# Second attention's last pair of heads in other PSUM banks, and a reordered tail of the final normalisation

### What is the reference?

```python
def layer_norm(x, g, b):
    mu = jnp.mean(xf, axis=-1, keepdims=True)
    var = jnp.mean(jnp.square(xf - mu), axis=-1, keepdims=True)
    y = (xf - mu) * lax.rsqrt(var + LN_EPS)
    return (y * g.astype(jnp.float32) + b.astype(jnp.float32)).astype(x.dtype)
...
        # stick_breaking_attention: 16 heads of 64, blocks of 128 queries
        z = jnp.einsum('bhqd,bhkd->bhqk', qblk, kh).astype(jnp.float32) * scale
        log_1m = jnp.where(mask, jax.nn.log_sigmoid(-z), 0.0)
        rev = lax.cumsum(log_1m, axis=3, reverse=True)
        log_a = jax.nn.log_sigmoid(z) + (rev - log_1m)
        a = jnp.where(mask, jnp.exp(log_a), 0.0)
        return jnp.einsum('bhqk,bhkd->bhqd', a.astype(vh.dtype), vh)
...
            mix = stick_breaking_attention(q, k_shared, v_shared) @ b_wo[j]
        x = layer_norm(DN_ALPHA * x + mix, ln_mix_g[i], ln_mix_b[i])
        ffn = conv_gated_ffn(x, ffn_w_up[i], ffn_w_gate[i], ffn_conv_w[i], ffn_conv_b[i], ffn_w_down[i])
        ple = jax.nn.sigmoid(x @ ple_w_gate[i]) * (p[i] @ ple_w_proj[i])
        x = layer_norm(DN_ALPHA * x + ffn + ple, ln_ffn_g[i], ln_ffn_b[i])
```

### What was edited?

The values of heads 14 and 15 go to banks 4 and 5 instead of 3 and 7, their matmuls no longer wait for the low parts of heads 12 and 13, and the projection's first seven steps wait for 14 heads instead of 15 (the eighth for 16, as before). At the end ScalarE makes the second half's deviation before the affine of pair (0, 1) instead of after it; the affine of pair (1, 2) goes from ScalarE to VectorE, behind its last scaling; and pair (1, 2) is stored after (1, 3), on a semaphore of its own.

```diff
-        out_ready, out_done = sem("out_ready"), sem("out_done")
+        out_ready, out_low, out_done = sem("out_ready"), sem("out_low"), sem("out_done")
...
+        def value_bank(h):
+
+            return 4 + h % 2 if h >= SB_HEADS - 2 else 4 * (h % 2) + 3
...
-            for n, (h, p) in enumerate(((0, 0), (0, 1), (0, 2), (1, 0), (0, 3), (1, 1), (1, 2), (1, 3))):
-                sp.wait_ge(out_ready, 2 * (n + 1))
+            for n, (h, p) in enumerate(((0, 0), (0, 1), (0, 2), (1, 0), (0, 3), (1, 1), (1, 3), (1, 2))):
+                if (h, p) == (1, 2):
+                    sp.wait_ge(out_low, 2)
+                else:
+                    sp.wait_ge(out_ready, 2 * (n + 1))
                 sp.dma_start(pair(out, p, cols(h)), pair(X, p, cols(h))).then_inc(out_done, 16)
...
             def sb_values(h, kcs):
                 if kcs[0] == 0:
                     pe.wait_ge(a_ready, h + 2)
-                    if h >= 2:
+                    if 2 <= h < SB_HEADS - 2:
                         pe.wait_ge(so_lo, h)
                 for kc in kcs:
                     for u in range(2):
-                        mm = nc.tensor.matmul(PS[u * 64:u * 64 + 64, 4 * u + 3, kc * P:T],
+                        mm = nc.tensor.matmul(PS[u * 64:u * 64 + 64, value_bank(h + u), kc * P:T],
...
-            mixed("wo", ((SYH, SYL), (SYH, SYL)), (so_lo, lambda k: max(2 * k + 2, SB_HEADS - 1)))
+            mixed("wo", ((SYH, SYL), (SYH, SYL)), (so_lo, lambda k: max(2 * k + 2, SB_HEADS - 2)))
...
-                a(SYH[pb:pb + 64, h // 2, :], PS[pb:pb + 64, 4 * (h % 2) + 3, :], ACT.Copy).then_inc(so_hi, 1)
+                a(SYH[pb:pb + 64, h // 2, :], PS[pb:pb + 64, value_bank(h), :], ACT.Copy).then_inc(so_hi, 1)
...
             finished(0, 0)
+            ln_std("down1", 1)
             finished(0, 1)
-            ln_std("down1", 1)
             finished(0, 2)
             finished(1, 0)
             finished(0, 3)
             finished(1, 1)
-            finished(1, 2)
             finished(1, 3)
...
+                dve.wait_ge(lt_ready, 2 * NP * LN_AFTER[stage] + NP + 1)
+                for m in (4, 5):
+                    x = X[:, m, cols(1)]
+                    v.tensor_scalar(x, x, col("out_g", KC + m), col("out_b", KC + m), ALU.mult, ALU.add).then_inc(out_low, 1)
...
-                    v.tensor_tensor(SYL[pb:pb + 64, h // 2, :], PS[pb:pb + 64, 4 * (h % 2) + 3, :],
+                    v.tensor_tensor(SYL[pb:pb + 64, h // 2, :], PS[pb:pb + 64, value_bank(h), :],
                                     SYH[pb:pb + 64, h // 2, :].bitcast(F32), ALU.subtract).then_inc(so_lo, 1)
```

### What did one profiled run look like?

How to read it: one execution, slowest core, us unless ns; L and a number is a source line. 1 busy time by engine, 2 the same in 40 slices (tenths; PEclk the granted TensorE clock), 3 DMA queues, 4 the chain that set the end, 5 groups by cost and what they waited for, 6 DMA issues and landing times.

```text
span 1968.8 us, 23105 instructions
## 1 busy us (share of the span) xinstructions
PE 1898.2 (96%) x9228; PEld 1528.8 (78%) x9228; DVE 1055.3 (54%) x1275; ACT 756.1 (38%) x981; POOL 173.2 (9%) x123
## 2 busy tenths in 40 slices
PE   5999999999999997999999999999999999999997
PEld 4767788877888675888888888788777788888886
DVE  6874342256445788745555533543675545555434
ACT  5533342244334446442323222643673522222223
POOL 5500000000001454110000000200000200000001
PEclk9999999999999998999999999999999999999999
DMA  9211222211222453122222333131102123222321
GB/s 396 86 65 47 86 104 100 92 65 43 75 97 86 131 142 130 65 86 94 98 100 92 107 108 107 65 107 65 43 1 97 65 86 107 87 105 87 125 87 65
DMA packets 31054, 186.48 MB, mean 95 GB/s; under 512 B 3329, under 2 KB 5505, under 8 KB 10498
## 3 DMA queue, kind: packets, MB, share of 16 engines
q1 hardware_dynamic: 29392, 175.96, 26.1%
q10 hardware_dynamic: 1586, 9.44, 1.2%
HBM read 174.64 MB, written 2.10 MB: 90 GB/s over the span
## 4 chain that ended last, share of the span: by engine, by line
PE 90%; ACT 5%; DVE 3%; issue 1%; DMA 1%; POOL 1%; ACTq 0%; DVEq 0%
PE PS L592 25%; PE PS L594 25%; PE PS L593 25%; PE PS L1141 2%; PE PS L660 1%; PE PS L661 1%; PE PS L662 1%; PE PS L1024 1%; PE PS L954 1%; ACT X L1559 1%; DMA RAW<-w 1%; PE PS L973 1%; PE PS L1112 1%; PE PS L1115 1%; ACT WH L1187 1%
## 5 line engine op out<-in xcount | busy, mean ns | idle before, releaser
L592 PE MATMUL PS<-H,WH 128*128 128x512 f32 (+1 forms) x1616 | 623.3, 386 | 25.9 <-POOL L L493 12.2
L594 PE MATMUL PS<-H,WL 128*128 128x512 f32 (+1 forms) x1616 | 616.2, 381 | 0.0
L593 PE MATMUL PS<-L,WH 128*128 128x512 f32 (+1 forms) x1616 | 615.9, 381 | 0.0
L1758 DVE TENSOR_TENSOR WL<-RAW,WH 128x2048 fp32r<-128x2048 f32 x135 | 310.8, 2303 | 267.2 <-ACT WH L1187 262.9
L592 PEld LDWEIGHTS PS<-H,WH 128*128 128x128 f32 x1616 | 304.3, 188 | 97.6 <-POOL L L493 13.7
L1187 ACT ACTIVATE WH<-RAW 128x2048 fp32r<-128x2048 f32 x143 | 272.8, 1909 | 227.3 <-PE PS L594 187.1
L594 PEld LDWEIGHTS PS<-H,WL 128*128 128x128 f32 x1616 | 304.0, 188 | 58.9
L593 PEld LDWEIGHTS PS<-L,WH 128*128 128x128 f32 x1616 | 304.3, 188 | 56.4 <-issue 0.2
L456 POOL TENSOR_TENSOR L<-X,H 128x512 fp32r<-128x512 f32 x32 | 46.7, 1466 | 1294.5 <-ACT H L1561 741.5
L1630 ACT ACTIVATE TT<-TT 128x512 f32<-128x512 f32 x44 | 27.8, 632 | 310.4 <-DVE TT L2443 310.4
L592 PE MATMUL PS<-FH,WH 128*128 128x512 f32 (+1 forms) x376 | 142.8, 380 | 0.0
(11 more groups left out here) (353 smaller groups left out, 2480.4 us busy)
## 6 DMA issues: line engine op xcount, KB each, us to landing
RAW<-w SPq DMA_DIRECT2D x148, 1024.0 KB, 4.9
HS<-HC SPq DMA_DIRECT2D x32, 264.0 KB, 5.0
ADA<-w_ada ACTq DMA_DIRECT2D x4, 1024.0 KB, 24.2
ADA<-w_ada SPq DMA_DIRECT2D x4, 1024.0 KB, 23.0
GA<-w_gate SPq DMA_DIRECT2D x1, 4096.0 KB, 19.3
PWR<-w_ple ACTq DMA_DIRECT2D x2, 1024.0 KB, 4.9
out<-X SPq DMA_DIRECT2D x8, 256.0 KB, 2.1
X<-x_t SPq DMA_DIRECT2D x2, 512.0 KB, 6.4
```

Of the source, the lines that this page charges most:

```text
L592: nc.tensor.matmul(ps, wh, xh, start=start, stop=False, skip_group_check=skip)
L593: nc.tensor.matmul(ps, wh, xl, start=False, stop=False, skip_group_check=skip)
L594: return nc.tensor.matmul(ps, wl, xh, start=False, stop=stop, skip_group_check=skip)
L1758: v.tensor_tensor(WL[:, p], RAW[:, p], WH[:, p].bitcast(F32), ALU.subtract).then_inc(w_lo, 1)
```

### What were the times without the change?

| what | before |
|---|---|
| median of 3 runs | 1968.79 us (1967.88 to 1972.45) |
| profiled execution, its own time | 1970.5 us |
| its span | 1968.8 us |
| TensorE matmul busy | 1898.2 us (96%) |
| VectorE, ScalarE, GpSimd busy | 1055.3, 756.1, 173.2 us |
| granted TensorE clock, mean | 0.996 |
| chain that ended last | PE 90%, ACT 5%, DVE 3%, issue 1%, DMA 1%, POOL 1% |
| sixteenth head's exponential (L1709) | 1478.38 to 1479.62 us |
| store of a pair: time on SyncE's queue, then issue to landing | 0.37 us, 2.1 us |

### Did it help?

Run time stayed within half a per cent, down by 0.2%.

| what | before | after |
|---|---|---|
| median, 13 runs each | 1971.29 us (1967.88 to 1973.49) | 1966.78 us (1964.53 to 1968.47) |
| ratio after to before | | 0.998, 95% interval 0.9973 to 0.9987 |
| span of the profiled execution | 1968.8 us | 1965.1 us |
| TensorE matmul busy | 1898.2 us | 1897.3 us |

The kernel is faster by 0.2%, between 2.6 and 5.3 us by the interval (0.0013 and 0.0027 of 1971.29), which is clear of noise although small. TensorE's busy time hardly moved: idle time went, no work.

What follows compares the result with a forecast made beforehand. The prediction took TensorE to bound both places until its last product, and the vector and scalar engines behind that. Gains of 3.6 + 0.1 = 3.7 us gave 1965.0 us, 8 times in 10 within 1963.4 to 1967.0.

Steps and rivals of the forecast that it cites:

- The attention term: End of second attention: last values start about 1479.85, projection about 1482.25 instead of 1485.88, so TensorE gains 3.6 us.
- The strongest way to be slower: After the attention: projection's second weight slot or a later normalisation comes no sooner, GpSimd's last pair slows; 1970.1 us, chance 0.02.
- The tail term: End of kernel: last affine ends near 1965.8 instead of 1966.2, last issue stays near 1966.3; 0.0 to 0.2 us gained.
- The named danger: End of kernel: VectorE's new affines slow GpSimd's last pair by one 1.26 us operation, moving the last store; slower: chance 0.02.
- The sum: Whole kernel: 3.6 us from the attention plus 0.1 us from the end make 3.7 us, giving 1965.0 us.

Runs made afterwards that it cites:

- tail part alone: The full change with its attention changes undone (old banks, low-part wait and fifteen-head wait back), leaving only the changes at the end: 1971.10 us against 1970.85, ratio 1.000.

### Why the time fell by 0.2%, and where the forecast was off

**The main cause.** The end of the second attention had two holes in TensorE's work, and the change closed both. The values of the last two heads no longer wait for PSUM banks that VectorE is still reading, and the projection no longer waits for a head that its first seven steps don't read. In the trace the stretch from the last sums over keys to the projection fell from 9.12 to 5.26 us. With this part alone the kernel took 1966.29 us against 1970.85, ratio 0.998 (0.9971 to 0.9989), the ratio of the full change. The tail part alone gave 1971.10 us, ratio 1.000 (0.9991 to 1.001). The new banks alone are worth 2.32 us (with them and the projection still waiting for fifteen heads the stretch takes 6.80 us), the wait for fourteen heads 1.56 us alone (7.56 us), and the two add up to the whole.

**The attention term.** The forecast put the holes at 3.6 us and the trace shows 3.86. Its mechanism held: the last values ran right behind the ones before them, and the projection right behind these. Of the 0.2 us that it missed, most is that the last values cost less when they follow the others without a break: both pairs of heads ran in 3.70 us together, against 1.47 + 2.39 = 3.86 us apart.

**Carried to the end.** The forecast held that TensorE paces all that follows, and the trace agrees: 469.90 us before and 469.93 after from the projection's first matmul to the last squares' matmuls. The strongest way to be slower, a gain eaten downstream, did not come about.

**The tail term: the step that failed.** The forecast had the last store issued no later than before, counted with the rest of the tail, and took from this 0.0 to 0.2 us of gain. The issue was placed rightly: 1962.18 - 1951.67 = 10.51 us after the last squares' matmuls began, against 1966.25 - 1955.78 = 10.47. But the forecast counted only the 0.37 us on SyncE's queue and put at nothing that two stores issued 0.42 us apart, each with 256 KB to move, can hold each other up. The DMA view of the end, in slices of 4.5 / 40 = 0.11 us, of before from 1964.3 on and then of after from 1961.5 on, shows stores with gaps between them before and the last two as one block after:

```profile
DMA  9999972189999960299999940499999930000000
GB/s 337 364 355 346 364 246 73 55 282 364 346 355 337 355 219 18 100 328 355 364 346 328 355 146 9 173 337 364 346 346 355 319 91 0 0 0 0 0 0 0
```

```profile
DMA  9993000000599999998998972000000000000000
GB/s 346 355 337 110 0 0 0 0 0 0 182 373 309 300 355 373 355 355 310 364 364 319 373 264 64 0 0 0 0 0 0 0 0 0 0 0 0 0 0 0
```

At about 345 GB/s a store of 256 KB takes some 0.76 us, so by this estimate the second waits 0.76 - 0.42 = 0.34 us behind the first, and it landed 2.5 us after its issue where the last store before took 2.1. The tail took 13.4 us instead of 13.0. When only the order of these two stores was turned round, so that the pair that VectorE had finished went first, the tail took 12.6 us.

The spacing goes with the landing in the other traces too. With the tail part alone, and with the full change waiting for fifteen heads, the last two stores are as close and the last again took 2.5 us; with the ready store first, the one issued 0.6 us behind its neighbour took 2.4 us; stores issued 0.9 us apart or more took 2.1 to 2.2 us. One thing stays open: in two traces the first of the eight stores, with no other near it, took 2.5 and 2.6 us, so closeness is not the only thing that can delay a landing. The price of the order, 0.8 us, is thus measured; that the later landing comes from the bytes of two stores in the same engines is read from the views, as no run here varied the spacing alone.

The Trainium skill, in DMA: Bandwidth & Descriptors, section Anatomy of one DMA — SWDGE (gpsimd) path, splits a transfer into a fixed part of about 2.0 us and a part that grows with the bytes. It is stated for transfers issued by another engine than here, and by it a lone store would take 2.0 us + 262144 / 436e3 us = 2.6 us, an estimate. The traces show 2.1 us, some 1.3 us beyond the 0.76 us of moving the bytes, and the measurement decides; the division fits what they show, two stores that overlap in the fixed part and queue up in the other.

**ScalarE's earlier deviation.** The forecast expected ScalarE to take up the statistics 0.85 us sooner, and it did so 1.06 us after the last squares' matmuls began (1952.73 - 1951.67), against 1.94 before (1957.72 - 1955.78). With the deviation alone moved, on top of the attention part, ScalarE ended 10.47 us after the squares' matmuls began, against 10.44 before, because it has the same affines to do in any order. Only taking an affine pair off it shortened its end, to 10.06 us, where GpSimd's last pair is the limit; the forecast had this at 1965.8 - 1955.78 = 10.0 us. It counted ten affines behind the deviation where the trace shows twelve (10 and then 2), as before, since one pair left ScalarE and another came behind the deviation. The slip did no harm, because GpSimd's last pair ends later than the first ten.

**The named danger was the wrong way round.** The forecast feared that VectorE's new affines would slow GpSimd's last pair. GpSimd's last two operations took 1.27 and 1.26 us, against 1.28 and 1.26 before, and VectorE was the slow one: its two affines took 1.10 and 1.42 us for 128x256, more than the 0.47 us that such an operation takes on the twice as large 128x512 beside an idle GpSimd.

**The sum.** The two stretches give 3.86 - 0.4 = 3.4 to 3.5 us, and the forecast said 3.7. That it came so close is partly luck: it had the attention 0.2 us too low and the tail 0.5 us too high. The timed medians differ by 4.5 us, with 2.6 to 5.3 us inside the interval; no stretch accounts for the 1 us more, and the interval doesn't ask for one. The forecast of 1965.0 us lies 1.8 us under the measured 1966.78 mainly because it counted down from a median of three runs, 1968.79, and over 13 runs the kernel before has 1971.29; from there the same sum gives 1967.6. No difference beyond 0.3%, held at a chance of 0.91, was right as to size, but as a verdict it hides a small gain that the runs do resolve: the interval 0.9973 to 0.9987 leaves out 1.

### What carries over to other kernels?

When TensorE is busy 96% of the time, look where a stage ends: a wait for a buffer's last reader and a wait for one head too many were worth 3.86 us together, and each could be read off the chain of waits as a hand-over between TensorE, ScalarE and VectorE. Store in the order in which the data gets ready: putting a finished store behind an unfinished one cost 0.8 us in the trace, twice what the freed engine had gained. A store issued 0.4 us behind another of 256 KB landed 0.3 to 0.4 us later than a lone one, which a sum of issue times doesn't show. Judge changes of this size by a stretch between two events of the trace; spans of two executions of the same code differ by more.

### What did the runs show of the hardware beyond that?

VectorE's tensor_scalar from SBUF to SBUF was slow beside GpSimd. The view of line 2280, eight of them on 128x512 in the middle of the kernel after, and of line 2422, the new affines on 128x256 (min, median and max in ns):

```profile
L2280 DVE TENSOR_SCALAR X<-X,PAR x8: 474/1321/1549, 774.5 to 782.1; 128x512 f32<-128x512 f32 x8
```

```profile
L2422 DVE TENSOR_SCALAR X<-X,PAR x2: 1096/1258/1420, 1958.3 to 1959.3; 128x256 f32<-128x256 f32 x2
```

Three of the eight started while GpSimd was idle and took 0.47 us; the five that started beside one of its tensor_tensor took 1.13 to 1.55 us. The two new ones, half as large, ended at 1959.42 and 1960.76 us, each 0.15 us or a little more after GpSimd's operation (1959.27 and 1960.60). In the same stretch VectorE's tensor_tensor with an operand in PSUM kept their 0.68 us. GpSimd can be the one that waits, too. Of its five operations beside the eight, the two that began while a VectorE operation of 0.47 us was under way took 1.48 and 1.47 us, the other three 1.29 to 1.30 us. The first three of the five:

```profile
774.03 1.30 POOL L460 TENSOR_TENSOR YL<-CV,YH 128x512 fp32r<-128x512 f32 x1 [0.36 <-ACT YH L1575]
775.69 1.48 POOL L460 TENSOR_TENSOR YL<-CV,YH 128x512 fp32r<-128x512 f32 x1 [0.36 <-ACT YH L1575]
777.33 1.29 POOL L460 TENSOR_TENSOR YL<-CV,YH 128x512 fp32r<-128x512 f32 x1 [0.17 <-ACT YH L1575]
```

The Trainium skill, in SBUF — State Buffer, section Terms, tells of a read and write port pair that VectorE and GpSimd share, held by one for a whole instruction while the other blocks. The trace agrees: the operation that began first ran at its short time, and the other took longer. No run here isolated this, and it did not reach the end of the span.
